# RWKV-7 recurrence: low halves of the weights computed on GpSimd instead of VectorE, and the keys' rounding on ScalarE issued ahead of the mixed values

**Profiler page.** How to read it: one execution, slowest core, us unless ns; L and a number is a source line. 1 busy time by engine, 2 the same in 40 slices (tenths; PEclk the granted TensorE clock), 3 DMA queues, 4 the chain that set the end, 5 groups by cost and what they waited for, 6 DMA issues and landing times.

```text
span 2116.3 us, 43501 instructions
## 1 busy us (share of the span) xinstructions
PE 1947.1 (92%) x18926; PEld 1505.0 (71%) x18926; DVE 1265.0 (60%) x1871; ACT 881.6 (42%) x1297; POOL 69.3 (3%) x102
## 2 busy tenths in 40 slices
PE   5999799999999999689999999999887599999997
PEld 2677566766776676478888888887765378888885
DVE  5662177777777777554555545455656667777532
ACT  3242245545546455343322222345336555444321
POOL 2000000000000000000000000000001000000000
PEclk8999999999999999889999999999999799999998
DMA  3224310111111100043222332332110032232331
GB/s 116 78 80 134 104 51 29 40 44 40 34 39 40 44 29 20 2 167 104 100 93 97 100 100 91 99 97 73 60 35 26 5 104 92 99 100 96 92 94 68
DMA packets 50443, 154.12 MB, mean 73 GB/s; under 512 B 8400, under 2 KB 10704, under 8 KB 49744
## 3 DMA queue, kind: packets, MB, share of 16 engines
q1 hardware_dynamic: 50112, 149.26, 21.7%
q10 hardware_dynamic: 144, 2.10, 0.3%
HBM read 145.04 MB, written 6.29 MB: 72 GB/s over the span
## 4 chain that ended last, share of the span: by engine, by line
PE 50%; DVE 4%; ACT 2%; issue 1%; DMA 0%; POOL 0%; POOLq 0%; ACTq 0%; DVEq 0%
PE bank L1397 15%; PE bank L1398 14%; PE bank L1396 14%; PE bank L1484 1%; PE bank L1485 1%; PE bank L1486 1%; PE bank L1521 0%; ACT w_hi L1603 0%; DVE room L2114 0%; DVE room L2081 0%; PE bank L1504 0%; PE bank L1565 0%; PE bank L1556 0%; PE bank L1467 0%; DVE w_lo L148 0%
## 5 line engine op out<-in xcount | busy, mean ns | idle before, releaser
L1603 ACT ACTIVATE w_hi<-raw 128x1024 fp32r<-128x1024 f32 (+2 forms) x200 | 202.9, 1016 | 515.1 <-PE bank L1398 467.6
L1396 PE MATMUL bank<-h_hi,w_hi 128*128 128x512 f32 x896 | 349.9, 391 | 0.1
L1397 PE MATMUL bank<-h_lo,w_hi 128*128 128x512 f32 x896 | 348.6, 389 | 0.0
L1398 PE MATMUL bank<-h_hi,w_lo 128*128 128x512 f32 x896 | 348.6, 389 | 0.0
L148 DVE TENSOR_TENSOR w_lo<-raw,w_hi 128x1024 fp32r<-128x1024 f32 (+2 forms) x200 | 234.3, 1173 | 166.8 <-ACT w_hi L1603 166.3
L1397 PEld LDWEIGHTS bank<-h_lo,w_hi 128*128 128x128 f32 x896 | 168.2, 188 | 35.7 <-issue 0.7
L1396 PEld LDWEIGHTS bank<-h_hi,w_hi 128*128 128x128 f32 x896 | 168.2, 188 | 35.7 <-issue 0.7
L1398 PEld LDWEIGHTS bank<-h_hi,w_lo 128*128 128x128 f32 x896 | 168.2, 188 | 35.0
L141 PE MATMUL bank<-xg_hi,g_hi 128*128 128x512 f32 x256 | 103.5, 404 | 25.3 <-DVE xg_lo L148 17.1
L1396 PE MATMUL bank<-y_hi,w_hi 128*128 128x512 f32 x256 | 101.0, 395 | 12.9 <-DVE y_lo L148 12.9
L670 ACT ACTIVATE swapT<-invT 64x256 f32<-64x256 f32 x160 | 66.4, 415 | 105.7 <-DVE invT L1128 57.5
(11 more groups left out here) (359 smaller groups left out, 4089.4 us busy)
## 6 DMA issues: line engine op xcount, KB each, us to landing
raw<-in_w_conv SPq DMA_DIRECT2D x64, 512.0 KB, 3.2
raw<-in_w_up SPq DMA_DIRECT2D x44, 512.0 KB, 3.3
raw<-in_w_out SPq DMA_DIRECT2D x32, 512.0 KB, 3.8
raw<-in_w_in SPq DMA_DIRECT2D x20, 512.0 KB, 3.3
g_raw<-in_w_g SPq DMA_DIRECT2D x16, 512.0 KB, 3.3
g_raw<-in_w_r SPq DMA_DIRECT2D x16, 512.0 KB, 3.8
w_k<-in_w_k SPq DMA_DIRECT2D x16, 512.0 KB, 3.3
w_v<-in_w_v SPq DMA_DIRECT2D x16, 512.0 KB, 3.5
```

Source lines behind the costliest of these rows:

```text
L1396: pe.matmul(to, whi, hi, start=begin, stop=False)
L1397: pe.matmul(to, whi, lo, start=False, stop=False)
L1398: last = pe.matmul(to, wlo, hi, start=False, stop=end)
L1603: act.activation(w_hi[:, g % RING, 0:width], raw[:, g % RAW, 0:width], ACT.Copy).then_inc(S("whi"), 1)
```

**Starting point.**

- median of the runs: 2124.29 us
- the profiled execution's own time: 2118.11 us
- its span in the trace: 2116.3 us
- TensorE busy: 1947.1 us, 92% of the span
- VectorE busy: 1265.0 us, 60%
- ScalarE busy: 881.6 us, 42%
- GpSimd busy: 69.3 us, 3%
- TensorE's granted clock, recurrence from 290 to 830 us: 1.00

**Reference program.**

```python
xr, xw, xk, xv, xa, xg = (lerp(j) for j in range(N_LERP))
r = xr @ w_in[0]
k = xk @ w_in[1]                      # 512x1024 @ 1024x2048
v = xv @ w_in[2]
w_log = -jax.nn.softplus(-(w0 + jnp.tanh(xw @ w1) @ w2).astype(f32)) - 0.5
decay = jnp.exp(-jnp.exp(w_log))
a = jax.nn.sigmoid((a0 + (xa @ a1) @ a2).astype(f32))
kk = heads(k * k_k)
kk = kk / jnp.maximum(jnp.linalg.norm(kk, axis=-1, keepdims=True), L2_EPS)
k = k.astype(f32) * (1.0 + (a - 1.0) * k_a.astype(f32))
def step(S, inp):                     # over the 512 tokens, for 32 heads of 64
    r_t, w_t, k_t, v_t, kk_t, kka_t = inp
    sa = jnp.einsum('bhvk,bhk->bhv', S, kk_t)
    S = (S * w_t[:, :, None, :] - sa[..., None] * kka_t[:, :, None, :]
         + v_t[..., None] * k_t[:, :, None, :])
    y_t = jnp.einsum('bhvk,bhk->bhv', S, r_t)
    return S, y_t
```

**Modification.** All subtractions for the low halves of the keys' and the values' weights in the recurrence go from VectorE to GpSimd; those of the values are one instruction of 128x1024 instead of two of 128x512, so the count that SyncE and TensorE wait for is halved. On ScalarE the rounding of the keys' weights for step c+2 moves from behind the exponentials to ahead of the copy of the mixed values (`mv`); ahead of the first step it moves to before the exponentials.

```diff
@@ sync @@
-                need(sp, S("wlo_v"), 2 * c)
+                need(sp, S("wlo_v"), c)
@@ gpsimd @@
+            def split(n, name):
+                pool.wait_ge(S("whi_" + name), n + 1)
+                split_lo(pool, wts[name][1][:, :], raw[name][:, :], wts[name][0][:, :]).then_inc(S("wlo_" + name), 1)
+
             def step(c, p=None):
                 q = c % 2 if p is None else p
                 if not (isinstance(c, int) and c == IC - 1):
+                    split(c + 1, "v")
                     prepare(c + 1, 1 - q)
+                    if more(c):
+                        split(c + 2, "k")
                     chunk_ends(c + 1, 1 - q)
 
             pool.memset(decays[:, :, 0:1], 1.0).then_inc(S("ones"), 1)
+            split(0, "k")
+            split(0, "v")
             prepare(0, 0)
+            split(1, "k")
             chunk_ends(0, 0)
@@ scalar @@
                     tanh_rate(c + 1, 1 - q)
+                if more(c):
+                    split(c + 2, "k")
                 act.wait_ge(S("mv_mm"), c + 1)
...
                     exps(c + 1)
-                if more(c):
-                    split(c + 2, "k")
                 if not last:
                     values(c + 1)
...
             roots(None, 0)
+            split(1, "k")
             exps(0)
-            split(1, "k")
             values(0)
@@ tensor @@
-                            pe.wait_ge(S("wlo_v"), 2 * n + 2)
+                            pe.wait_ge(S("wlo_v"), n + 1)
@@ vector @@
-            def split(n, name, part, parts):
-                dve.wait_ge(S("whi_" + name), n + 1)
-                at = slice(part * DC * P // parts, (part + 1) * DC * P // parts)
-                split_lo(dve, wts[name][1][:, at], raw[name][:, at], wts[name][0][:, at])\
-                    .then_inc(S("wlo_" + name), 1)
...
                 states(4)
-                if not last:
-                    split(c + 1, "v", 0, 2)
                 added(1)
                 states(5)
                 masked_low(2)
                 states(6)
-                if not last:
-                    split(c + 1, "v", 1, 2)
                 added(2)
...
                     decayed_keys(c + 1)
-                if more(c):
-                    split(c + 2, "k", 0, 1)
                 if not last:
                     bonuses(c + 1, 1 - q)
 
-            split(0, "k", 0, 1)
-            split(0, "v", 0, 2)
-            split(0, "v", 1, 2)
             channels(0, 0)
...
             decayed_keys(0)
-            split(1, "k", 0, 1)
             bonuses(0, 0)
```

**Estimate beforehand.** Bound taken: TensorE and VectorE alternating in a 38.45 us step. GpSimd's hold turns the gain into a loss of 11 us over 15 steps; with the first key product's 1.7 us, about 13 us more: 2135 us, between 2110 and 2150.

**Effect.** About level: a run takes 0.38% more time than it did.

The changed kernel takes 2132.76 us (median; 2121.63 to 2139.65) against 2123.05 us for the one before, measured side by side. The medians lie 9.7 us apart; the ratio over all runs, by which the kernels are compared from here on, is 1.0038, 95% interval 1.0023 to 1.0053, or about 8 us more.

The account below looks back on a forecast made before the run.

Parts of the forecast that it names:

- The keys' subtraction of 1.22 us alone lay on the path: Recurrence step, before the first inverse: removing VectorE's keys' subtraction starts the chain earlier, 0.95 us over 14 steps, 13 us.
- A VectorE subtraction that meets GpSimd's stands still: Earlier phase: VectorE's SBUF subtraction took 1.52 instead of 0.69 us; the first inverse's product would likewise be held until 622.5.
- The step then loses 0.75 us: Recurrence: the held product for the inverse comes some 0.8 us later than before; 15 steps of 0.75 us, 11 us.
- The first key product starts 1.7 us later: First key product: waits behind GpSimd's slower subtraction and starts 1.7 us later; with the steps' loss about 13 us more.
- The keys' subtraction on GpSimd and ScalarE's new order fall into slack: Recurrence step: the keys' subtraction falls in 1.3 us of VectorE slack, the moved rounding in ScalarE's wait of 1.35 us.
- The strongest way to the other side: Engines share, the inverse keeps about 1 us lead, kernel ends near 2112 us; faster by over 0.5% had chance 0.2.

**Why the prediction was right on the time, and where its sum was wrong.**

The changed kernel took 2132.76 us where 2135 was forecast, slower as forecast, but by 0.38%. The main cause of that outcome is GpSimd's subtraction for the values: while it runs, VectorE's product for the first inverse, which reads both operands from SBUF, stands still and takes 1.77 instead of 0.69 us, and this hold gives back the 0.95 us per step that taking the keys' subtraction off VectorE had won. With that one subtraction started behind the first inverse, the kernel took 2120.05 us. A second cause, which the prediction did not have, is that the load of the keys' weights comes earlier: with it alone put back by about 2 us the kernel took 2126.9 us.

Four kernels make a square of these two causes (ratio to the kernel before, measured beside each; 95% intervals are 0.15 to 0.18% to either side):

| | keys' load early, as changed | keys' load about 2 us later |
|---|---|---|
| values' subtraction meets the first inverse, as changed | 1.0038 | 1.0007 |
| values' subtraction behind the first inverse | 0.9986 | 0.9954 |

The hold costs 0.52 and 0.53% (about 11 us), the early load 0.31 and 0.32% (about 6.5 us), and the two add up. The hold is clear of those intervals, the load only just. Without both, the change is worth 0.46%, about 10 us.

Point by point:

- **The keys' subtraction of 1.22 us alone lay on the path and was worth 0.95 us a step, 13 us in all.** Right for the step, not shown for the sum. With neither cost the shortest steps took 37.50 instead of 38.45 us, 0.95 less, and the middle one of 15 was 0.80 shorter. Of the 13 us about 10 came (2113.08 us): two steps in that kernel's profile took 41.1 us, with stalls of 1.9 us and a lower clock behind them. With the values' halves back in their old places on VectorE the shortest steps took 37.51 us: those halves had only filled its waits for TensorE.
- **A VectorE subtraction that meets GpSimd's stands still until GpSimd is done.** Right, and not only for subtractions. In the changed kernel the product began at 625.01 us, GpSimd ended at 626.23 and the product at 626.78 us. The Trainium skill (SBUF — State Buffer, section "Who interferes with whom") says that a VectorE instruction with two SBUF inputs contends with a GpSimd instruction that reads SBUF, that the ports they share are an exclusive lock, and that the order of issue decides which of the two blocks. This case's traces agree: 1.77 against 0.69 us for the product, 2.50 against 1.22 us for the keys' scan, and no change for masks with one operand in PSUM (1.29 and 1.28 us for two).
- **The step then loses 0.75 us.** This term was mis-sized: an ordinary step lost 0.13 us (38.58 against 38.45). The hold itself cost 1.08 us against the 0.95 won; the error was GpSimd's time, scaled from 1.48 us for 511 columns to 2.95 for 1024, where it measured 2.35 to 2.40. So the hold ended half a microsecond earlier than reckoned. The 15 steps' 11 us shrink to 2. The row it was scaled from was probably lengthened itself: GpSimd began it at 29.45 us, inside a VectorE product with two SBUF operands (29.29 us, 0.74 us long). Where GpSimd began ahead of VectorE's product with two operands (1563.97 against 1564.20 us in the trace before), its own of 128x512 took 1.31 us; twice that is 2.62 us, still above the 2.37 measured for 1024, as if a part of the time did not grow with the columns. The Trainium skill (GPSIMD Engine Reference, section "Instruction dispatch") gives about 2.5 cycles for each element as the floor of a two-input loop; at the 1.2 GHz that the same page lists, that is an estimate of 2.13 us, to which the measured 2.37 us is nearer than to 2.95.
- **The first key product starts 1.7 us later, behind GpSimd's slower subtraction.** Near in number (251.97 against 250.13 us, 1.8 later), but GpSimd's 2.35 against VectorE's 1.23 us explains only 1.1 of it; the rest is a later start of the recurrence and of its first load, which the change does not touch.
- **The keys' subtraction on GpSimd and ScalarE's new order fall into slack.** Right. The scan that GpSimd holds took 2.50 us, and the normalised keys behind it, which had waited 1.30 us for ScalarE, no longer wait. ScalarE's wait ahead of the mixed values fell from 1.35 to 0.41 us and stayed a wait.
- **What the sum left out: an earlier subtraction releases its buffer earlier.** SyncE could issue the keys' load 0.96 us behind that of r instead of 2.97. The two bursts together made TensorE stall on issue for 7.0 instead of 4.0 us between 290 and 830 us, and one such stall was followed by three microseconds at a granted clock of 0.52. With the load alone put back the waits fell to 4.4 us and the median from 2132.76 to 2126.9 us. TensorE waits there, as far as the trace can show it, for its own instructions, which come by DMA too: each such stall of over 0.5 us ends 1.2 to 1.5 us behind a 16 KB packet of the instruction queue, and with the load early that packet came only when the two loads' packets ran out, 743.27 us in the longest case, 0.2 us after TensorE had stopped. The rows do not name the engine whose instructions a packet carries.
- **The strongest way to the other side, that the engines share and the kernel ends near 2112 us,** did not come about. That time was nevertheless what the change is worth without its two side effects: 2113.08 us.

So the mechanism was right, and that the total came within 2 us was luck: a loss that was reckoned too large by about 9 us stood in for one of about 6.5 us that was not reckoned at all.

**What to carry to other kernels.**

Work that goes to GpSimd must not meet a VectorE instruction with two SBUF operands on the path: here 2.4 us of it cost 1.08 us a step in one place and nothing 3 us later, behind masks that read PSUM. Whenever an engine is made to finish earlier, look at which load its semaphore releases and at what the load then runs beside; one more wait in the load queue was worth 0.3% here, in each of two kernels. A forecast is to be checked term by term even when the total fits.

**What the runs showed of the hardware that was not expected.**

- Two loads (256 and 512 KB) issued within 1 us were in two of 15 steps followed by TensorE stalls of 2.0 and 3.0 us without any semaphore to wait for, each ending behind a packet of the instruction queue; issued 2.7 us apart the longest stall was 1.8 us.
- A stall of 2 us in a stretch that is otherwise full can be followed by a spell at the lower clock (0.52 for 3 us, or 0.72 over 6 us), and then its price is more than its length: the step with the 2.03 us stall took 41.39 instead of 38.58 us, and with both edits the two steps with stalls of 1.9 us took 41.1 instead of 37.50. It need not be: behind a stall of 2.99 us the clock stayed at 1.00, and that step took 40.66 instead of 38.58 us.
- GpSimd's subtraction of 128x1024 took 2.35 to 2.40 us whether or not VectorE waited for it; in the one place where it began inside a VectorE product with two SBUF operands (`tha`, from 269.40 us) it took 2.69 us, and the product for r that came after it 2.70 instead of 0.68.
